# Summing the squares of x over its slices on GpSimd, ahead of one product with the ones

## The diff under test

ScalarE writes the square of slice 0 into `square` and the others into the two halves of `sq` in turn. GpSimd adds each of the seven others onto `square`, in place. TensorE does one round of products with the ones, over `square`, behind the last projection product of the first block. The semaphore `added` replaces `picked`, whose two counts go to `gates.set` (so its thresholds grow by two), and the counts of `summed` start at 1 instead of 8.

```diff
@@ tensor
                 for k in range(KD):
-                    pe.wait_ge(squared, k + 1)
-                    for n in range(NT):
-                        mm = pe.matmul(ps[:, ss_of, n, 0:TW], ones[:], sq[:, k % 2, n * TW:(n + 1) * TW],
-                                       start=(k == 0), stop=(k == KD - 1))
-                    mm.then_inc(summed, 1)
                     pe.wait_ge(lo_done[0], 1)
                     pe.wait_ge(x_lo, k + 1)
...
                 mm.then_inc(proj_done[0], 1)
+                pe.wait_ge(added, KD - 1)
+                for n in range(NT):
+                    mm = pe.matmul(ps[:, ss_of, n, 0:TW], ones[:], square[:, n * TW:(n + 1) * TW], start=True, stop=True)
+                mm.then_inc(summed, 1)
                 pe.wait_ge(mean, 2)
                 gates.product(pe)
@@ scalar
                     act.activation(hn[0][:, k, :], x[:, k, :], ACT.Copy, scale=w1[:, k:k + 1]).then_inc(x_hi, 1)
-                    if k >= 2:
-                        act.wait_ge(summed, k - 1)
-                    act.activation(sq[:, k % 2, :], x[:, k, :], ACT.Square).then_inc(squared, 1)
+                    if k >= 3:
+                        act.wait_ge(added, k - 2)
+                    act.activation(sq[:, k % 2, :] if k else square, x[:, k, :], ACT.Square).then_inc(squared, 1)
...
-                act.wait_ge(summed, KD)
+                act.wait_ge(summed, 1)
                 act.activation(by_tile(rb[:]), ps[:, ss_of, :, 0:TW], ACT.Ln, scale=1.0 / D, bias=floor[:]).then_inc(mean, 1)
@@ gpsimd
+                for k in range(1, KD):
+                    pool.wait_ge(squared, k + 1)
+                    if k >= 2:
+                        pool.wait_ge(added, k - 1)
+                    pool.tensor_tensor(square, square, sq[:, k % 2, :], ALU.add).then_inc(added, 1)
                 pool.wait_ge(consts, 80)
```

More of the change, by code:

```diff
@@ L151, in exponentials_1 @@
         act.wait_ge(self.dve_step, 1)
-        act.wait_ge(self.set, 3)
+        act.wait_ge(self.set, 5)
         act.activation(rows_a[0:HA, :], self.rows_c[0:HA, :], ACT.Exp, scale=-1.0).then_inc(step, 1)
@@ L171, in constants @@
         dve.memset(self.mask, 1.0).then_inc(self.set, 1)
-        dve.wait_ge(self.set, 4)
+        dve.wait_ge(self.set, 6)
         dve.memset(self.mask[:, 0:TP].rearrange("p (c t) -> p c t", t=CH)[:, :, 0:1], 0.0).then_inc(self.set, 1)
@@ L235, in arithmetic_7 @@
         dve.wait_ge(done, 13)
-        dve.wait_ge(self.set, 6)
+        dve.wait_ge(self.set, 8)
         dve.tensor_tensor_scan(rows_a[gr, :], mask[gr, :], y[gr, :], 0.0, ALU.mult, ALU.add).then_inc(done, 1)
@@ L305, in projection_phase @@
         squared, summed, mean = m.sem("c_squared"), m.sem("c_summed"), m.sem("c_mean")
-        x_hi, x_lo, picked = m.sem("c_xhi"), m.sem("c_xlo"), m.sem("c_picked")
+        x_hi, x_lo, added = m.sem("c_xhi"), m.sem("c_xlo"), m.sem("c_added")
         rows_done, turned, cols_done = m.sem("c_rows"), m.sem("c_turned"), m.sem("c_cols")
@@ L403, in _ @@
                         next_block(i, h)
-                pe.wait_ge(picked, 2)
+                pe.wait_ge(gates.set, 2)
                 for b in range(NZ + 2):
@@ L473, in _ @@
                         act.activation(out[:, h, :], raw[:, h, 0:T], ACT.Silu).then_inc(z_done[h], 1)
-                        act.wait_ge(summed, i * 2 + (KD + h - 2 * I_Z))
+                        act.wait_ge(summed, i * 2 + (1 + h - 2 * I_Z))
                         act.activation(square, one((qkv[1], q)[h], i - I_Z), ACT.Square).then_inc(squared, 1)
@@ L479, in _ @@
                     if b == 2:
-                        act.wait_ge(summed, KD + NQK)
+                        act.wait_ge(summed, 1 + NQK)
                         for n in range(NT):
@@ L562, in _ @@
                 dve.memset(eps[:], DK * EPS)
-                dve.memset(pick[:], 0.0).then_inc(picked, 1)
-                dve.wait_ge(picked, 1)
+                dve.memset(pick[:], 0.0).then_inc(gates.set, 1)
+                dve.wait_ge(gates.set, 1)
                 for n in range(HA):
                     ins = dve.memset(pick[:, n, n:n + 1], 1.0)
-                ins.then_inc(picked, 1)
+                ins.then_inc(gates.set, 1)
                 dve.memset(ones[:], 1.0).then_inc(mean, 1)
@@ L660, in _ @@
                     if b == 2:
-                        dve.wait_ge(summed, KD + NQK)
+                        dve.wait_ge(summed, 1 + NQK)
                         for n in range(NT):
```

## What the kernel has to compute

```python
def rmsnorm(x, w):
    xf = x.astype(jnp.float32)
    y = xf * lax.rsqrt(jnp.mean(xf * xf, axis=-1, keepdims=True) + EPS)
    return (y * w.astype(jnp.float32)).astype(x.dtype)
...
    m, hist_a, hist_b, hist_c, s_a, s_b = token_mixers(
        rmsnorm(x, norm1_w), hist_a, hist_b, hist_c, s_a, s_b, seg_lens, *mix_w)
...
    proj = jnp.einsum('bld,dp->blp', hn, w_in)
```

## Where the time went without the edit

| what | before |
|---|---|
| median of 3 runs | 1466.95 us (1462.25 to 1473.39) |
| span of the profiled execution | 1463.4 us |
| TensorE busy | 1332.7 us (91%) |
| VectorE busy | 948.1 us (65%) |
| ScalarE busy | 638.1 us (44%) |
| GpSimd busy | 301.3 us (21%) |
| TensorE busy, 36 to 45 us | 9.00 of 9.00 us, granted clock 1.00 |
| GpSimd busy, 7 to 20 us | 0.00 us |

### Profiler output for the unedited kernel

The page is one execution under the profiler, slowest core; times in us unless marked ns, Lnnn a source line. Parts: engine busy times, 40 slices in busy tenths (PEclk is TensorE's granted clock), DMA queues, the critical chain, the costliest instruction groups (busy, mean ns, idle before and its releaser), DMA issues. The chain is left out here.

```text
span 1463.4 us, 22288 instructions
## 1 busy us (share of the span) xinstructions
PE 1332.7 (91%) x8165; PEld 1193.5 (82%) x8165; DVE 948.1 (65%) x1328; ACT 638.1 (44%) x960; POOL 301.3 (21%) x320
## 2 busy tenths in 40 slices
PE   7999999999999988999999959999937999999990
PEld 5999999999999978998998727888736888888870
DVE  4579766622245345868676767556278999999973
ACT  6331211122220023444443353333216888888874
POOL 0111111100000003646461101000003333333320
PEclk9999999999999998999999759999958999999995
DMA  5010112232111136363441764343155999998938
GB/s 218 29 44 29 58 58 89 90 113 86 64 59 58 47 84 188 71 126 75 99 79 50 267 204 151 122 130 90 56 190 178 269 271 266 268 267 271 283 58 290
DMA packets 118684, 199.21 MB, mean 136 GB/s; under 512 B 64412, under 2 KB 89244, under 8 KB 113732
## 3 DMA queue, kind: packets, MB, share of 16 engines
q1 hardware_dynamic: 103028, 140.70, 31.2%
q0 software_dynamic: 15568, 57.37, 14.1%
HBM read 202.12 MB, written 49.41 MB: 172 GB/s over the span
## 5 line engine op out<-in xcount | busy, mean ns | idle before, releaser
L98 PE MATMUL c_ps<-hn_lo,c_whi 128*128 128x368 f32 x936 | 177.5, 332 | 0.0
L98 PE MATMUL c_ps<-hn_hi,c_wlo 128*128 128x368 f32 x936 | 176.7, 331 | 0.0
L98 PE MATMUL c_ps<-hn_hi,c_whi 128*128 128x368 f32 x936 | 176.7, 331 | 0.0
L2359 DVE TENSOR_TENSOR e_winlo<-e_win,e_winhi 128x2048 fp32r<-128x2048 f32 x66 | 151.2, 2292 | 21.2 <-ACT e_winhi L2287 19.2
L98 PEld LDWEIGHTS c_ps<-hn_lo,c_whi 128*128 128x128 f32 x936 | 159.4, 188 | 4.8 <-issue 4.8
L98 PEld LDWEIGHTS c_ps<-hn_hi,c_wlo 128*128 128x128 f32 x936 | 159.9, 188 | 0.0
L98 PEld LDWEIGHTS c_ps<-hn_hi,c_whi 128*128 128x128 f32 x936 | 159.9, 188 | 0.0
L82 ACT CAST c_whi<-near 128x1024 fp32r<-128x1024 f32 x40 | 41.9, 1047 | 216.5 <-PE c_ps L98 216.5
L2287 ACT CAST e_winhi<-e_win 128x2048 fp32r (+1 forms) x66 | 122.7, 1914 | 3.8 <-DMA e_win<-in_w_gate_up 2.6
L2200 POOL DMA_INDIRECT x_rows<-e_ys,idx_out x33 | 81.7, 2476 | 146.7 <-ACT e_ys L2312 146.7
L603 DVE SCALAR_TENSOR_TENSOR c_y<-c_raw,c_taps,c_y 128x1128 f32<-128x1128 f32 x60 | 83.7, 1394 | 7.0 <-DVE c_y L599 2.1
(11 more groups left out here) (508 smaller groups left out, 2686.9 us busy)
## 6 DMA issues: line engine op xcount, KB each, us to landing
e_win<-in_w_gate_up SPq DMA_DIRECT2D x33, 2048.0 KB
e_wdn<-in_w_down SPq DMA_DIRECT2D x33, 1024.0 KB
near<-in_w_in SPq DMA_DIRECT2D x40, 512.0 KB, 3.5
rc_eb<-g_rows SPq DMA_DIRECT2D x10, 1040.0 KB, 5.9
o_land<-in_w_out SPq DMA_DIRECT2D x8, 768.0 KB, 6.6
x_rows<-o_land POOLq DMA_DIRECT2D x12, 512.0 KB, 4.9
near<-g_rows SPq DMA_DIRECT2D x10, 507.0 KB
kv<-in_xT SPq DMA_DIRECT2D x4, 1104.0 KB, 9.7
```

Source lines behind the costliest of these rows:

```text
L98: mm = pe.matmul(dst, left(x, k), right(z, k), start=(n == 0 and k == 0), stop=(n == 2 and k == ks - 1))
L2359: dve.tensor_tensor(win_r[1][:, r % 2, ks, :], landed(win, here)[:, ks, :], win_r[0][:, r % 2, ks, :].bitcast(F32), ALU.subtract).then_inc ...
```

## Timing with the edit

Change in run time: +0.49%.

The changed kernel takes 1473.66 us (median of 9 runs, 1472.15 to 1475.90) against 1466.95 us (median of 9 runs, 1462.25 to 1473.39): a ratio of 1.0049, 95% interval 1.0034 to 1.0064. That is slower by about 7 us, where 4 us less were forecast.

A forecast was written before the change was run, and what follows sets the result against it. The prediction took TensorE to bound the first 40 us; additions, one product and Ln would put the gate product at 36.6 instead of 40.15 us, 3.5 us less. It forecast 1463 us, 8 times in 10 between 1456 and 1470.

The forecast's parts named there:

- TensorE bounds the first 40 us: First 40 of 1463.4 us: ScalarE waits for TensorE's sums, its last Square coming 1.14 us late.
- a shift of the gate product reaches the end of the projection: From about 52 us TensorE runs without a gap through the projection, so an earlier start should reach that stage's end.
- Seven rounds of sums leave TensorE: First 40 us: seven of eight rounds leave TensorE, at most 7 x 2.02 = 14.1 us, not all on the path.
- finishes its last Square near 30 us: ScalarE then sets the pace: 18.8 us of scalings and Squares plus 2.7 of casts, ending near 30 instead of 33.2 us.
- Seven additions of about 2.8 us end near 33.4 us: GpSimd's chain beside ScalarE: seven additions of 1104 elements, about 2.8 us each (an estimate), from about 13.8 us.
- TensorE, its products long done, idles: Before the gate product TensorE waits for the Ln, ending near 36.6 us; gate product then, instead of 40.15, 3.5 us less.
- The way to the other side: All 72 products at half pace from 13 us: gate product near 42.7 us, time about 1470 us; no separate chance given.
- The later stages are untouched: Behind the gate product: everything follows its earlier start, 3.5 us less, up to 5, and later stages do not change.

## Afterwards

### Why the prediction was wrong

**The main cause.** The change made the kernel take 1473.66 us instead of 1466.95, where some 4 us less were forecast. While GpSimd adds the squares, VectorE and GpSimd take turns instead of working side by side. VectorE's low parts of x, which TensorE needs for its products, take 3.24 us each in the middle of this stretch instead of 1.37, the last is ready at 36.38 us, and the gate product starts at 43.73 us instead of 40.15. The run that shows it: seven additions of the same size put beside the unchanged kernel, their sums unused, brought its gate product to 44.89 us and made it take 1.0045 times as long (1.0028 to 1.0061). The other way round, the changed kernel with additions of 8 columns instead of 1104 had its low parts back at 1.37 us, its gate product at 32.94 us and a ratio of 0.9964. This accounts for the 3.6 us at the gate product, of about 7 us in all (5 to 9 by the interval). The rest, the last point but one below, stays open.

The Trainium skill states the rule in "SBUF — State Buffer", section "Who interferes with whom": a VectorE instruction with two inputs in SBUF contends with a GpSimd instruction that reads SBUF, and whichever starts first makes the other wait. By that rule the trace agrees: the low part reads x and its high part, both in SBUF, and ended 1.17 us after the addition that was running. The same section says that TensorE and ScalarE wait for nobody there; ScalarE's scaling took 1.21 us before and after.

**Point by point.**

- TensorE bounds the first 40 us, and a shift of the gate product reaches the end of the projection: right. The changed kernel's trace is 3.63 us behind that of the unchanged kernel at 100 us, and at 500 us too.
- Seven rounds of sums leave TensorE, and ScalarE, no longer held up by them, finishes its last Square near 30 us: right, it ended at 28.84. The rounds were priced too high, though: 2.02 us is the length of a round's record, but the next product started 1.58 us after the last round did (38.35 against 36.77 us), so the seven held TensorE for some 11 us and not 14.1.
- Seven additions of about 2.8 us end near 33.4 us: close, at 33.94, but by luck. Their mean was 2.82 us with the waiting for VectorE inside it; each ended 2.0 us after the VectorE instruction that it had waited for. The prediction named no such waiting.
- "TensorE, its products long done, idles" for the sum: this is the step that failed. It put the effect of GpSimd's additions on VectorE, and so on the products, at nothing, without a reason. VectorE's low parts took up to 3.25 us instead of 1.37, and the last product started at 40.27 us, after GpSimd was done; the added squares had been ready for 6.5 us and waited for TensorE. The chain that ended last was not the additions but the low parts beside them.
- The way to the other side was TensorE at half pace from 13 us on, with the gate product at 42.7 us and 1470 us. That is near the measured 43.73 us, but for another reason. The clock did fall, to a mean of 0.74 of full speed between 20 and 40 us, after TensorE had stood still for 4 us at a time. With those gaps filled by spare products it was 1.00, and the gate product came at 41.82 us, 1.9 us earlier but still later than before the change; the ratio was 1.0033. So the half pace is a share of the loss and itself a result of VectorE's delay. The Trainium skill says in "TensorE: Matmul & The Clock Gate", section "What's actually happening", that the slow clock is the default and activity releases it; the trace agrees, with products 0.31 us apart after a 4.22 us wait, at a granted clock of 0.50 (1.2 GHz), and 0.17 apart once TensorE had worked for a while.
- "The later stages are untouched": not borne out. 3.6 us are lost at the gate product, about 7 in the time. A delay of the same 3.6 us, made with spare products ahead of the unchanged kernel's gate product, costs 1.0024 (1.0008 to 1.0040), about its own length; this interval and the change's (1.0034 to 1.0064) overlap. In the changed kernel's trace another 2.4 us go in the recurrence, between 540 and 796 us. The trace with the spare products loses 2.5 us there too, but that of the unused additions beside the unchanged kernel, 4.7 us late, loses nothing. Where the additions were moved to VectorE, the gate product came 4.5 us early, 2.8 of that went in the same stage, and the time was the same (0.9992, 0.9978 to 1.0006). What decides whether a run takes this longer course in the recurrence was not found. It is not more waiting inside VectorE's instructions, in sum: its busy time grew by 12.2 us in the whole kernel, and by as much (11.5 to 23.7 us) between 13 and 37.5 us alone. One thing differs with it in most traces: in the recurrence GpSimd waits for a transfer, near<-g_rows, six or seven times in four of the five traces that lose time there (59 to 72 us in all), but four or five times in the fifth and in the three others (36 to 49 us). That alone shows no cause.
- At its end the changed kernel's trace lags 10.2 us behind that of the unchanged kernel, which overstates the change: a second trace of the unchanged kernel was 1.1 us ahead of the first at 100 us and 2.2 behind it at the end, with nothing changed.

### What to carry to other kernels

Before work is moved to an idle GpSimd, look at which VectorE instructions run in the same stretch, and whether they and GpSimd's would read tensors from SBUF. Here the two engines took turns: a pair took about 3.2 us where the low part alone had taken 1.37, and TensorE, which needed the low parts, paid for both. The same additions on busy VectorE (1.30 us each) brought the gate product to 35.65 us, and on idle GpSimd to 43.73. A longer mean of an instruction that nobody edited, at the same count and with its idle time gone, is the sign to look for in a profile.

### What the runs showed of the hardware that was not expected

The turns are exact and go both ways. Every addition of 128x1104 ended 2.0 us after the VectorE instruction that it had waited for, the first one too, so no run shows one alone; every low part that had waited ended 1.17 us after an addition. One pair took about 3.2 us. Additions of the same size that read two slices of x, beside the unchanged kernel, ended some 2.4 us after the VectorE instruction instead; why is not known. Even the shortest VectorE instruction, the 128x512 split of the gate weights, took 2.62 us instead of 0.69: it ended 0.55 us after the addition that it waited for. Filling TensorE's gaps with products that nobody reads kept its granted clock at 1.00 and gained 1.9 us at the gate product, with no clear gain in the time (1.0033 against 1.0049).
